# First expert layer: pair outputs stored to device memory and fetched per token by indirect transfers, in place of a scatter by matmul

### What does this kernel compute?

```python
def hier_moe(h, w_group, b_group, w_expert, b_expert, w1, w3, w2):
    ...
    e_prob, e_idx = lax.top_k(jax.nn.softmax(le, axis=-1), TOP_K)      # TOP_K = 2
    weights = g_prob * e_prob / jnp.sum(e_prob, axis=-1, keepdims=True)
    ...
    def expert_block(args):
        xb, e = args
        return (jax.nn.silu(xb @ w1[e]) * (xb @ w3[e])) @ w2[e]        # 1024 -> 512 -> 1024
    yb = lax.map(expert_block, (buf.reshape(n_blk, BLK, d), blk_e))
    y = yb.reshape(n_rows, d)[dest] * sw[:, None].astype(h.dtype)
    return jnp.zeros_like(h).at[stok].add(y)
```

### Which lines change?

For the first expert layer alone, the scatter leaves the loop. ScalarE copies both halves of the pair's rows out of PSUM and stores the 128 rows of 1024 (0.5 MB) to `y_rows` in device memory. VectorE works out, ahead of the loop, the row number of each token's two results (`y_index`) and their two weights (`y_share`). After the loop GpSimd issues eight indirect transfers (4 tiles x 2 results, 128 rows each) into `facc` and `hT`; ScalarE scales the first, and VectorE adds the second. The second layer keeps its loop.

```diff
+            def rows_back():
+                pool.wait_ge(y_indexed, 1)
+                pool.wait_ge(y_stored, 16 * (PAIRS + 1))
+                for m in range(4):
+                    for j, dst in enumerate((first_rows[m], second_rows[m])):
+                        at = bass.IndirectOffsetOnAxis(ap=y_index[:, 2 * m + j:2 * m + j + 1], axis=0)
+                        pool.indirect_dma_start(dst, None, y_rows, at).then_inc(y_back[m], 16)
...
# ScalarE, first layer
+                            act.wait_ge(y_stored, stored.value())
+                            act.wait_ge(mm_a, jobs.next())
+                            act.activation(ySlot[:, 0:512], psum[:, 7, :], ACT.Copy).then_inc(a_free, 1)
...
+                            act.activation(ySlot[:, 512:1024], psum[:, 2, :], ACT.Copy).then_inc(a_free, 1)
+                            act.wait_ge(a_free, so_far(a_free))
+                            act.dma_start(y_rows[bass.ds(2 * P * i + P * b, P), :], ySlot).then_inc(y_stored, 16)
...
+                    for m in range(nt):
+                        act.wait_ge(y_back[m], 32)
+                        act.activation(first_rows[m], first_rows[m], ACT.Copy, scale=y_share[:, 2 * m:2 * m + 1]).then_inc(y_scaled, 1)
...
# VectorE, start of the layer
-                dve.memset(shareT[:, 0:nt, :], 0.0)
-                dve.memset(ySlot, 0.0)
-                dve.memset(facc[:, 0:nt, :], 0.0).then_inc(v_step, 1)
+                if l == 0:
+                    dve.memset(ySlot, 0.0).then_inc(y_zeroed, 1)
...
# VectorE, after the loop
+                def combine():
+                    for m in range(nt):
+                        dve.wait_ge(y_scaled, m + 1)
+                        dve.scalar_tensor_tensor(first_rows[m], second_rows[m], y_share[:, 2 * m + 1:2 * m + 2], first_rows[m], ALU.mult, ALU.add).then_inc(v_step, 1)
...
# TensorE, first layer: the loop without add_pair and without the transposes of the shares
+                def stored_pairs():
...
+                        for b in range(2):
+                            pe.wait_ge(a_free, a_done.value(back=2))
+                            up(psum[:, 4, :], b)
+                            if b:
...
+                                mod_block(psum[:, 7, :], [mod_w[k // 4][:, k % 4, :] for k in range(KB)], mod_product)
...
+                            up(psum[:, 0, :], b)
...
+                            gather(1 - b, 0)
+                            gather(1 - b, 1)
+                            v_done.n += 1
+                            pe.wait_ge(v_free, v_done.value())
+                            for f in range(4):
+                                inst = transpose(psum[:, 1, P * f:P * f + P], act_[:, P * f:P * f + P])
...
+                            pe.wait_ge(v_free, v_done.value())
+                            pe.wait_ge(a_free, a_done.value(back=2))
...
+                                        inst = pe.matmul(psum[64 * e:64 * e + 64, 2 if h else 7, :], actT[:, f, 64 * e:64 * e + 64], m,
+                                                         start=f == 0, stop=f == 3)
```

More of the change, by code:

```diff
@@ L211, in build @@
         mark = sb("mark", [P, 2])
+        y_rows = nc.dram_tensor("y_rows", (EXPERTS * SLOTS, D), f32).ap()
+        y_index, y_share = sb("y_index", [P, 8], i32), sb("y_share", [P, 8])
+        first_rows = [facc[:, m, :] for m in range(4)]
+        second_rows = [hT[:, 2 * m:2 * m + 2, :].rearrange("p k n -> p (k n)") for m in range(4)]
+        slot_base = sb("slot_base", [P, EXPERTS])
         late_rounds = sb("late_rounds", [1, 1], i32)
@@ L265, in build @@
         rounds_ready = sem("rounds_ready")
+        y_zeroed, y_stored, y_indexed, y_scaled = (sem(n) for n in ("y_zeroed", "y_stored", "y_indexed", "y_scaled"))
+        y_back = [sem(f"y_back{m}") for m in range(4)]
         late = [{n: sem(f"late_{n}{l}") for n in ("loaded", "free", "product", "v", "a", "step", "round", "added")} for l in range(2)]
@@ L402, in _ @@
             rsqrt_rows(4)
+            rows_back()
             pads()
@@ L660, in moe @@
                 own.setdefault(sil_ready.name, Tally(sil_ready))
[L661 to L670, removed]
+                stored = Tally(y_stored, 16)
@@ new lines, in moe @@
+                if l == 0:
+                    act.wait_ge(y_zeroed, 1)
+                    act.dma_start(y_rows[0:P, :], ySlot).then_inc(y_stored, 16)
+                    stored.n = 1
+                    with laps(act, PAIRS // 2, {jobs: 6, chunks: 24, own[sil_ready.name]: 2, own[a_free.name]: 8, stored: 2}) as i:
+                        for b in range(2):
+                            act.wait_ge(used, chunks.next(4))
+                            act.activation(siluG, psum[:, 4, :], ACT.Silu).then_inc(sil_ready, 1)
+                            act.wait_ge(sil_ready, so_far(sil_ready))
+                            gathered(1 - b)
+                            act.wait_ge(y_stored, stored.value())
+                            act.wait_ge(mm_a, jobs.next())
+                            act.activation(ySlot[:, 0:512], psum[:, 7, :], ACT.Copy).then_inc(a_free, 1)
+                            act.wait_ge(a_free, so_far(a_free))
+                            act.wait_ge(used, chunks.next(8))
+                            act.activation(ySlot[:, 512:1024], psum[:, 2, :], ACT.Copy).then_inc(a_free, 1)
+                            act.wait_ge(a_free, so_far(a_free))
+                            act.dma_start(y_rows[bass.ds(2 * P * i + P * b, P), :], ySlot).then_inc(y_stored, 16)
+                            stored.n += 1
+                    for m in range(nt):
+                        act.wait_ge(y_back[m], 32)
+                        act.activation(first_rows[m], first_rows[m], ACT.Copy, scale=y_share[:, 2 * m:2 * m + 1]).then_inc(y_scaled, 1)
+                else:
+                    with laps(act, PAIRS // 2, {jobs: 6, chunks: 24, own[sil_ready.name]: 2, own[a_free.name]: 6}):
+                        for b in range(2):
+                            act.wait_ge(used, chunks.next(4))
+                            act.activation(siluG, psum[:, 4, :], ACT.Silu).then_inc(sil_ready, 1)
+                            act.wait_ge(sil_ready, so_far(sil_ready))
+                            gathered(1 - b)
+                            act.wait_ge(mm_a, jobs.next())
+                            act.activation(ySlot[:, 0:512], psum[:, 7, :], ACT.Copy).then_inc(a_free, 1)
+                            act.wait_ge(a_free, so_far(a_free))
+                            chunks.n += 8
@@ L746, in next_bank, with so_far_many @@
                 return psum[:, (job[0] - 1) % 4, :]
+            def so_far_many(sem, n):
+                return own.setdefault(sem.name, Tally(sem)).next(n)
             def gains2():
@@ L760, in init @@
                 dve.tensor_scalar(nsink[:, :], pa("sink"), -1.0, None, ALU.mult)
+                dve.tensor_scalar(slot_base[:, :], co("rank_e"), -float(SLOTS), float(SLOTS * EXPERTS), ALU.mult, ALU.add)
                 dve.tensor_scalar(sub8[:, :], pa("subln"), (1 - LAM_INIT) * 128 ** 0.5, None, ALU.mult).then_inc(v_step, 1)
@@ L1212, in moe @@
                 tiles = [0, 1, 2, 3][2 * l:]
-                dve.memset(shareT[:, 0:nt, :], 0.0)
-                dve.memset(ySlot, 0.0)
-                dve.memset(facc[:, 0:nt, :], 0.0).then_inc(v_step, 1)
-                dve.wait_ge(v_step, so_far(v_step))
+                if l == 0:
+                    dve.memset(ySlot, 0.0).then_inc(y_zeroed, 1)
+                else:
+                    dve.memset(shareT[:, 0:nt, :], 0.0)
+                    dve.memset(ySlot, 0.0)
+                    dve.memset(facc[:, 0:nt, :], 0.0).then_inc(v_step, 1)
+                    dve.wait_ge(v_step, so_far(v_step))
                 scalers(nt)
@@ L1247, in add_pair, with places, tab @@
                             dve.wait_ge(v_free, so_far(v_free))
-                selector(pick[:, 0], 0, False, False)
-                selector(share[:, 0], 0, True, True)
-                selector(pick[:, 1], 2, False, True)
+                def places():
+                    def tab(a, w=EXPERTS, at=0):
+                        return route[:, a, 0:nt, at:at + w]
+                    dve.scalar_tensor_tensor(tab(5), tab(13), SLOTS - 1.0, slot_base[:, None, :].to_broadcast([P, nt, EXPERTS]), ALU.min, ALU.add)
+                    dve.tensor_scalar(tab(6), tab(13), float(SLOTS), None, ALU.is_lt).then_inc(v_step, 1)
+                    dve.wait_ge(v_step, so_far(v_step))
+                    for j in range(2):
+                        dve.scalar_tensor_tensor(tab(7), tab(8 + j), 0.0, tab(5), ALU.is_gt, ALU.mult)
+                        dve.tensor_tensor(tab(10), tab(8 + j), tab(6), ALU.mult).then_inc(v_step, 1)
+                        dve.wait_ge(v_step, so_far(v_step))
+                        dve.tensor_reduce(tab(2, 1, 12 + j), tab(7), AX, ALU.add)
+                        dve.tensor_reduce(y_share[:, j:8:2], tab(10), AX, ALU.add).then_inc(v_step, 1)
```

(128 more changed lines are left out.)

### Where does the old version spend its time?

The page is one execution under the profiler, slowest core; times in us unless marked ns, Lnnn a source line. Parts: engine busy times, 40 slices in busy tenths (PEclk is TensorE's granted clock), DMA queues, the critical chain, the costliest instruction groups (busy, mean ns, idle before and its releaser), DMA issues.

```text
span 2809.7 us, 30325 instructions
## 1 busy us (share of the span) xinstructions
PE 2532.4 (90%) x11446; PEld 1430.8 (51%) x11446; DVE 877.6 (31%) x1782; ACT 397.8 (14%) x964; POOL 85.6 (3%) x106
## 2 busy tenths in 40 slices
PE   5989979999999997998799999998879999888998
PEld 3458464444444443446543344334466844475853
DVE  2566232222222225627311212113371001461000
ACT  1035120000000001104110000001241000141000
POOL 1200000000000001200000000000000000000000
PEclk8999979999999998999799999999989999998999
DMA  7520218999999994220199999995503443412441
GB/s 270 179 91 1 90 50 318 359 335 334 338 358 344 341 343 167 77 74 1 60 332 386 394 396 394 394 393 190 169 1 120 150 151 124 130 45 90 150 158 74
DMA packets 257972, 587.86 MB, mean 209 GB/s; under 512 B 9184, under 2 KB 19424, under 8 KB 257760
## 3 DMA queue, kind: packets, MB, share of 16 engines
q1 hardware_dynamic: 257456, 584.55, 57.2%
q10 hardware_dynamic: 288, 1.19, 0.1%
q0 software_dynamic: 144, 0.97, 0.1%
HBM read 585.63 MB, written 1.05 MB: 209 GB/s over the span
## 4 chain that ended last, share of the span: by engine, by line
PE 75%; DMA 10%; DVE 9%; issue 3%; ACT 1%; POOL 1%; SPq 1%; DVEq 0%; ACTq 0%; POOLq 0%
PE psum L1849 12%; PE psum L1616 10%; DMA ring<-in_w 9%; PE psum L2045 8%; PE psum L2058 8%; PE psum L1835 7%; PE psum L1862 6%; PE psum L1912 5%; PE psum L1549 4%; PE psum L1963 3%; PE psum L1684 3%; PE psum L1709 3%; PE psum L1608 2%; PE psum L1555 1%; POOL rstd L367 1%
## 5 line engine op out<-in xcount | busy, mean ns | idle before, releaser
L1849 PE MATMUL psum<-ring,arena 128*64 128x512 f32 x2048 | 466.3, 599 | 65.0 <-DMA ring<-in_w 62.0
L1616 PE MATMUL psum<-ring,hT 128*128 128x512 f32 x832 | 362.4, 593 | 5.4 <-issue 2.1
L1849 PEld LDWEIGHTS psum<-ring,arena 128*64 128x64 f32 x2048 | 153.1, 137 | 372.2 <-issue 338.3
L1616 PEld LDWEIGHTS psum<-ring,hT 128*128 128x128 f32 x832 | 155.9, 190 | 195.2 <-issue 191.0
L1246 DVE TENSOR_TENSOR arena<-arena,psum 128x512 f32<-128x512 f32 x204 | 140.3, 688 | 354.2 <-PE psum L1862 354.2
L1912 PE MATMUL psum<-ring,arena 128*64 128x512 f32 x1024 | 226.8, 595 | 0.0
L2058 PE MATMUL psum<-ring,arena 128*128 128x512 f32 x512 | 220.3, 592 | 3.2 <-DVE arena L1447 3.2
L2045 PE MATMUL psum<-hT,ring 128*128 128x256 f32 x1024 | 221.5, 379 | 1.3 <-DVE hT L1312 1.3
L2045 PEld LDWEIGHTS psum<-hT,ring 128*128 128x128 f32 x1024 | 194.4, 190 | 28.0 <-DVE hT L1312 1.7
L1835 PE MATMUL psum<-arena 128*128 128x128 f32 x1632 | 201.0, 281 | 7.4 <-DVE arena L1234 7.4
L1835 PEld LDWEIGHTS psum<-arena 128*128 128x128 f32 x1632 | 192.1, 196 | 27.1 <-issue 27.1
(11 more groups left out here) (246 smaller groups left out, 1863.2 us busy)
## 6 DMA issues: line engine op xcount, KB each, us to landing
ring<-in_w SPq DMA_DIRECT2D x384, 1024.0 KB, 9.5
ring<-in_w_ff SPq DMA_DIRECT2D x64, 1024.0 KB, 5.3
ring<-in_w_mod SPq DMA_DIRECT2D x32, 1024.0 KB, 8.6
hT<-in_w_mod SPq DMA_DIRECT2D x16, 1024.0 KB, 11.0
ring<-in_w_in_c SPq DMA_DIRECT2D x12, 1024.0 KB, 5.6
ring<-in_w_in SPq DMA_DIRECT2D x12, 1024.0 KB, 5.9
ring<-in_w_out SPq DMA_DIRECT2D x8, 1024.0 KB, 5.1
ring<-in_w_in_ab SPq DMA_DIRECT2D x6, 1024.0 KB, 5.2
```

The lines of the kernel that those rows point to most:

```text
L1616: inst = pe.matmul(bank, hT[:, k, P * m:P * m + P], w[k], start=k == 0, stop=k == KB - 1)
L1849: inst = pe.matmul(out[64 * e:64 * e + 64, :], xgT[:, b, k, 64 * e:64 * e + 64], m, start=k == 0, stop=k == KB - 1)
```

### How fast was the old version?

| what | before |
|---|---|
| profiled execution, span | 2809.7 us |
| measured time, median of 3 | 2817.37 us |
| PE busy | 2532.4 us (90%) |
| DVE busy | 877.6 us (31%) |
| ACT busy | 397.8 us (14%) |
| POOL busy | 85.6 us (3%) |
| bytes moved, mean rate | 587.86 MB, 209 GB/s |

### Did it help?

Change in run time: +0.78%.

The kernel became a little slower: 2845.87 us (median of 7 runs, 2839.58 to 2852.75) against 2821.29 us (7 runs of the kernel before beside them, 2815.23 to 2837.59). The ratio is 1.0078, with a 95% interval from 1.0055 to 1.0102.

A forecast was written before the change was run, and what follows sets the result against it. In the first expert layer's loop TensorE was taken as the limit, a little above a transfer floor that binds after the change. 2817 - 60 (loop) - 5 (ahead) + 27 (behind) = 2779, say 2780 us, range 2757 to 2803.

The forecast's parts named there:

- a gain of 60 us: First layer's loop: TensorE sheds work until weights bind; 215 MB plus 8.4 MB at 392 GB/s take about 569 us.
- TensorE busy 602 of 629.9 us: First layer's loop before the change: TensorE taken as the limit, a little above a floor set by transfers at 341 GB/s.
- the 13.4 us of waits for weights in 300 us: First layer's loop before the change: gate matmuls already waited this long for weights, and the wait was forecast to grow.
- The prediction's way to a slower kernel: First layer's loop: stores break up weights, 223 MB at 341 GB/s take 655 us, kernel about 2864 us; chance of slower 0.05.
- The tail: Behind the first layer's loop: store landing, fetches and competing prefetch, 25 to 35 us for 8, plus 3: about +27 us.
- Ahead of the loop: Before the first layer's loop: clearing the accumulator (3.47 us) and the first share go away, about -5 us.
- The lower clock behind the tail: After the first layer's loop: TensorE idles during the fetches and may restart at a lower clock; no size given.

### Why was the prediction wrong?

The prediction was 2780 us (2757 to 2803), a gain; the kernel took 2845.87 us, 0.78% slower than before.

**The main cause.** The change adds a tail that nothing hides and gets nothing for it in the loop. From the end of the last third-weight block to the end of the update of X it now takes 46.5 us, before 21.9. With the last store's landing and the fetches taken out of that stretch (rows of zeros fetched early in their place) it took 19.7 us and the kernel was level with the one before, 1.0015 (0.9996 to 1.0034). The loop, which was to pay for the tail with a gain of 60 us, went from 635.2 to 649.7 us: its weight transfers still stood still once a pair of experts (with an order of work in which they don't, the loop took 591.6 us), and the stores, worth 27.6 us, came on top.

**The step that failed: that the loop's 215 MB and the stores' 8.4 MB would move at the 392 GB/s of the second layer's loop, in about 569 us, a gain of 60 us.** It took for granted that the transfers would run without a break once TensorE had less to do, as they do in the second layer. They don't. For each pair TensorE works through one up block (the matmuls with the two first weights), the other, the whole gather, the turning and half of the third weight's block; from the last up matmul to there, about 13 us, it gives back no slot of the six-slot ring. The ring fills, and the transfers lose some 3 to 5 us in each pair (a DMA share of 0.02 in 641 to 644 us of the trace). The scatter had stood between the two up blocks; taking it out left that hole as it was and made TensorE wait instead. With half of the gather moved between the two up blocks, and nothing else changed, the standstill vanished, the rate went from 345 to 381 GB/s, a round of two pairs from 81.8 to 74.4 us, and the kernel took 2793.42 us, 0.9888 of the kernel before.

**What was misread in the profile before.** TensorE busy 602 of 629.9 us looked like the limit, and a DMA share of 0.92 like room. Both kernels have the same standstill, and both move about 345 GB/s (343 before, 345 after, in 500 to 900 us). The loop before was already held to nearly the same pace by the transfers and their pauses; the 13.4 us of waits for weights in 300 us were a sign of it. What TensorE sheds came back as waits and slow matmuls: 105 us of waits for weights in place of 26, 16 us for VectorE's copy that the gather no longer hides, and 39 us in up matmuls at a lower clock (271.0 us busy in this loop in place of 231.9).

**Slower through the stores?** The prediction's way to a slower kernel was that the stores break up the weight stream and the loop keeps its 341 GB/s, 2864 us. The rate did stay low, and the loop came out near the 655 us of that way, but by luck: with stores of 8 KB in place of 512 KB the rate was still 350 GB/s. The stores cost 27.6 us over the loop, where the prediction's 8.4 MB at 392 GB/s come to 21; with the small stores the loop took 622.1 us, 13 us less than before the change, where 215 MB at 392 GB/s would take 548.

**The tail: right.** Forecast +27 us, for the last store's landing, the one-by-one fetches and the competing weights; measured +24.6. The last store took 8.29 us to land beside the refilling ring, eight issues 1.25 us apart took 8.9 us, and the last fetch landed 12.86 us after its issue. With the weights held back until the rows were in, these were 2.62 and 6.50 us and the tail 34.5 us: 12 us of it are contention. The Trainium skill (DMA: Bandwidth & Descriptors, "Issuing engines are not separate DMA queues") says that transfers started from different engines run on the same 16 DMA engines and interleave; these landings agree.

**Ahead of the loop: right.** Forecast -5 us for the clearing and the first share that go, measured -4.6.

**The clock.** Behind many waits of 2 to 4 us the granted clock is 0.50, 1.2 of 2.4 GHz, for some microseconds (not behind all: one of 3.6 us at 536 us left it at 1.00), and the loop's mean is 0.93. The Trainium skill (TensorE: Matmul & The Clock Gate, "HAM oscillation — how this bites in real kernels") counts such slow stretches as lost time. This trace agrees that the clock falls, and not on the loss: with two filler matmuls put at each of two places in a pair, the clock was 0.99 in 500 to 900 us (0.94 without) and the kernel took 2847.9 us, the same as without them. In this loop, paced by transfers, the slow matmuls lie in time that TensorE would have waited. The lower clock behind the tail, which the prediction thought possible, cost nothing that shows: all that follows took 1739.0 us, before 1740.1.

### What carries over to other kernels?

A transfer queue with a fixed number of slots is only as fast as its consumer's longest stretch without a release allows: before counting on the rate of a neighbouring loop, look in windows of a microsecond or two whether the transfers stand still, and put work that frees nothing between the blocks that do. A DMA share of 0.92 beside an engine at 95% can mean that both wait for each other in turn, and then taking work from the engine gains nothing until the order changes. Work moved out of a loop to its end is paid in full there if the next stage waits for it, and it meets the prefetch of that stage.

### What did the runs show beyond that?

- Spare TensorE time in the loop after was large: 18.2 us of added matmuls in a round of two pairs (81.8 us) lengthened it by 1.4 us.
- An indirect fetch of 128 rows of 4 KB kept GpSimd for about 0.94 us and came every 1.25 us; it landed after 9.7 to 10.5 us (medians) beside the weights, and after 5.9 to 6.2 us with the weights held back.
- Beside a 0.5 MB store the transfers were slower than without: 321 GB/s in 646 to 654 us, with a share of 0.92, against 397 GB/s before the standstill. How much of it is the store and how much the restart wasn't tried.
